# Order of transposes and left products in the levels of a block triangular inversion

## The chip, the cores and the metric
The kernel runs on one core of one Trainium2 chip. The metric is the device time of one execution in microseconds (us); the time before is the median of three runs. One further execution was taken with the hardware profiler, and all rows below come from it.

## The reference, cut to what matters
The program is a decoder trunk of two layers over 512 tokens of width 1024, in float32. The change concerns layer 0, whose mixer runs 4 gated DeltaNet heads and 8 RWKV-7 heads side by side. For each chunk of tokens the DeltaNet heads solve a unit lower triangular system:

```
a_mat = where(strict, beta * (k @ k.T) * decay, 0)
sol = triangular_solve(a_mat + eye, rhs, lower=True, unit_diagonal=True)
```

The RWKV heads are a token-by-token recurrence in the reference,

```
sa = einsum('bhvk,bhk->bhv', S, -kk_t)
S = S * w_t + outer(sa, kk_t * a_t) + outer(v_t, k_t)
```

and the kernel brings them into the same chunked form, with a triangular system of their own. Both kinds of head then need the inverse of (I + A) for a strictly lower triangular A, 12 heads in all. The rest of the trunk (projections, sparse attention, two MLPs, norms) is not touched.

## The kernel before, in words
The 512 tokens are taken in 4 tiles of 128 (`NT = 4`, loop variable `k`). For each tile all 12 inverses are built at once, in `LEVELS - 1 = 6` doubling levels. The heads stand in 6 pairs, and the pairs in two groups of three: group 0 and group 1. The running inverse is `Ti`. One level `lv` is made of these steps.

- GpSimd (`level_a`, L970) copies the blocks of A that the level needs into `Ac`, of which there are two sets, taken in turn. It may write the set of level lv once the left products of level lv-2 are done (semaphore `x_ready`; its third copy waits for group 1).
- TensorE (`level_x`, L1094) makes the left products `X = Ac' Ti` (L1101), 6 matmuls of 64 rows for each group. The trace records each of them twice, so that a group shows as x12 and a level as x24. It waits for `ac_in` and for `t_sb`, the inverse of the level before for this group.
- ScalarE (`level_u`, L1348) copies half of the columns of `Ti` into `Tc` for both groups. TensorE transposes these (L1109, 3 full-size transposes for each group) into banks 3 and 4, and ScalarE copies the result to `U` (L1351), group 0 and then group 1.
- VectorE (`level_x` of its own, L1481) multiplies X with a mask into `Xb`, group 0 and then group 1.
- TensorE (`level_y`, L1119) makes the second product `U Xb`, group 0 and then group 1, and VectorE (`level_t`, L1488) adds it to `Ti`.

Each engine runs its own list in the order written out by hand; there is no planner. In the first three tiles other work stands between `level_x` and `level_y` on TensorE, all of it for the next tile. Level 1 has `gates` and `cumulate` (L1017, L1025), level 2 `products` (L1044), levels 3 and 4 `scores` (L1065), level 5 `turn_nb` and `turn_kt` (L1005). More stands between one level's `level_y` and the next `level_x`. On VectorE the masked copy of group 1 is followed, in the same queue, by `gates`, `scaled`, `products` or `scores` (L1462, L1463, L1468), depending on the level. In the last tile nothing is inserted on TensorE between X and the second product; VectorE has `finished` (L1515, L1516) in levels 3 and 4, `states` in levels 1 and 2 and `gate_parts` in level 5, and ScalarE copies weights for the stage behind (L1658) in levels 3 to 5. ScalarE's `values` (L1324) stands behind U of level 2, and `level_a` of level 6 in the last tile is followed on GpSimd by `gated` (L945).

Before the first level of a tile `turn_a` and VectorE's `start_t` (L1474, L1475) set up `Ti`. After the sixth level `turn_t` (L1126) transposes it, and `recur` carries the state of the tile forward. In level 1 of the later tiles the transposes of group 0 and group 1 also wait for `s_done` and `o_done`, VectorE's last reads of banks 3 and 4 in the recurrence of the tile before.

Of the kernel before, what the change touches and what calls it, by code (L numbers as in the profile page):

```python
# [146 lines left out]
def program(nc, wstream, x, pos, params, consts, rows, out):  # L147
    with ExitStack() as ctx:
        sems = {}

        def sem(name):
            if name not in sems:
                sems[name] = ctx.enter_context(nc.semaphore(name))
            return sems[name]
# [719 lines left out]
        def half_of(m, lv, second):  # L874

            return m.rearrange("p q (m two b) -> p q m two b", two=2, b=1 << lv)[:, :, :, second, :]
# [4 lines left out]
        def as_half(m, lv):  # L881

            return m.rearrange("p (q m b) -> p q m b", q=m.shape[1] // 64, b=1 << lv)
# [11 lines left out]
        def even(n, lv, gr):  # L895

            return T_PER * n + (gr + 2 if lv == 0 else 3 + 2 * (lv - 1) + gr + 1)

        def event(n, lv, gr):
            return X_PER * n + 2 * (lv - 1) + gr + 1  # L900
# [101 lines left out]
        def chunk_pe(pe, z_products):  # L1002
# [91 lines left out]
            def level_x(n, lv):  # L1094
                for g in range(2):
                    pe.wait_ge(sem("ac_in"), A_PER * n + 3 * (lv - 1) + g + 2)
                    pe.wait_ge(sem("t_sb"), even(n, lv - 1, g))
                    for j in range(3):
                        for q in range(2):
                            pr, r = 3 * g + j, slice(64 * q, 64 * q + 64)  # L1100
                            ins = pe.matmul(as_half(bank[g][r, 64 * j:64 * j + 64], lv), Ac[:, lv % 2, pr, r], half_of(Ti[:, pr, q:q + 1], lv, 0),  # L1101
                                            start=True, stop=True)
                    ins.then_inc(sem("x_ready"), 1)
                for g in range(2):
                    pe.wait_ge(sem("tc_sb"), event(n, lv, g))
                    if lv == 1 and n:
                        pe.wait_ge(sem("o_done" if g else "s_done"), n)
                    for j in range(3):
                        ins = pe.transpose(bank[3 + g][:, j * P:(j + 1) * P], Tc[:, 3 * g + j, :], ident)  # L1109
                    ins.then_inc(sem("u_turned"), 1)  # L1110
# [121 lines left out]
            for k in range(NT):  # L1232
                ahead = k + 1 < NT
                turn_a(k)
                if k:
                    recur(k - 1)
                level_x(k, 1)
                if ahead:
                    gates(k + 1)
# [4 lines left out]
                if ahead:  # L1244
                    turn_v(k + 1)
                    turn_k(k + 1)
                level_x(k, 2)
                if ahead:
                    products(k + 1)
                level_y(k, 2)  # L1250
                level_x(k, 3)
                if ahead:
                    scores(k + 1, 0)
# [1427 lines left out]
```

## Time and profile before
| what | value |
|---|---|
| median of 3 runs | 1589.49 us (1587.09 to 1589.57) |
| profiled execution | 1591.32 us |
| its span, first to last instruction | 1589.5 us |
| mean granted TensorE clock | 0.974 of full speed |
| four inversions with their recurrences | about 252 to 428.8 us of the span |

In the rows, PE is TensorE, PEld its weight loads, DVE is VectorE, ACT ScalarE and POOL GpSimd. A line number such as L1101 is that of the kernel before. An arrow in square brackets names what ended the idle time ahead of a group, where the engine was idle. Starts are counted from the span's start. Matmuls are pipelined: one starts before the one ahead of it has ended, so a row's duration is from the first start to the last end.

### The profile page before, as it was taken

Reading aid. Unit: us, or ns where it says so; the run is one execution under the profiler, and the core shown is the slowest. Engines: PE = TensorE matmul, PEld = TensorE weight load, DVE = VectorE, ACT = ScalarE, POOL = GpSimd, SP = SyncE. Lnnn points to the kernel's source line nnn. Section 1 sums busy time; section 2 is a strip of 40 time slices with the busy share of each in tenths; the row PEclk is TensorE's granted clock in tenths of the full one; section 3 lists DMA queues with packets and bytes.
Section 4 is the critical chain, followed back from the end, with each engine's and each line's share of the span. In section 5 each row is a group of like instructions: output and inputs, shape, how many; then the busy total and the mean of one; then the engine's idle time right before and its main releaser. Section 6 shows DMA issues by size and latency. Waiting matters only on the chain.

```text
span 1589.5 us, 24886 instructions
## 1 busy us (share of the span) xinstructions
PE 1501.0 (94%) x9841; PEld 1243.3 (78%) x9841; DVE 841.4 (53%) x1393; ACT 669.3 (42%) x1153; POOL 90.4 (6%) x132
## 2 busy tenths in 40 slices
PE   6999998999999999999999977899979999999997
PEld 4776776787778888878888864888868888878886
DVE  4376646767675552244347344688747443234433
ACT  5544324535544442134335335676636442124421
POOL 0100013323300000000000000100000000000000
PEclk8999999999999999999999988899999999999999
DMA  6221200000152233322331313000041333323321
GB/s 221 80 80 66 87 7 15 2 2 2 55 186 80 93 95 104 107 80 93 114 112 54 114 46 106 2 2 2 2 133 53 90 97 106 98 75 94 118 80 53
DMA packets 32606, 119.36 MB, mean 75 GB/s; under 512 B 3697, under 2 KB 3825, under 8 KB 32497
## 3 DMA queue, kind: packets, MB, share of 16 engines
q1 hardware_dynamic: 29808, 108.84, 21.6%
q10 hardware_dynamic: 2688, 8.98, 1.6%
q8 instruction: 79, 1.29, 0.3%
q14 instruction: 31, 0.25, 0.0%
HBM read 115.71 MB, written 2.10 MB: 74 GB/s over the span
## 4 chain that ended last, share of the span: by engine, by line
PE 74%; DVE 9%; ACT 2%; issue 2%; ACTq 0%; DVEq 0%
PE bank L320 19%; PE bank L321 18%; PE bank L322 18%; PE bank L2395 2%; PE bank L2408 2%; PE bank L1119 2%; PE bank L2384 1%; PE bank L2235 1%; PE bank L2385 1%; PE bank L1101 1%; PE bank L1065 1%; DVE nmax L2465 1%; PE bank L1109 1%; PE bank L1005 1%; DVE ul_m L442 1%
## 5 line engine op out<-in xcount | busy, mean ns | idle before, releaser
L313 DVE TENSOR_TENSOR wl_m<-ring,wh_m 128x1024 fp32r<-128x1024 f32 x136 | 166.6, 1225 | 178.7 <-ACT wh_m L305 176.3
L305 ACT ACTIVATE wh_m<-ring 128x1024 fp32r<-128x1024 f32 x136 | 144.3, 1061 | 210.0 <-PE bank L322 207.3
L320 PE MATMUL bank<-uh_m,wh_m 128*128 128x512 f32 (+2 forms) x576 | 216.6, 376 | 3.5 <-DVE ffo L1929 1.9
L322 PE MATMUL bank<-uh_m,wl_m 128*128 128x512 f32 (+2 forms) x576 | 215.9, 375 | 0.0
L321 PE MATMUL bank<-ul_m,wh_m 128*128 128x512 f32 (+2 forms) x576 | 215.9, 375 | 0.0
L320 PE MATMUL bank<-wh_m,hh 128*128 128x512 f32 x448 | 174.4, 389 | 0.0
L321 PE MATMUL bank<-wl_m,hh 128*128 128x512 f32 x448 | 174.3, 389 | 0.0
L322 PE MATMUL bank<-wh_m,hl 128*128 128x512 f32 x448 | 174.3, 389 | 0.0
L1919 DVE TENSOR_TENSOR hraw<-hraw 128x512 f32<-128x512 f32 x64 | 44.3, 692 | 166.8 <-ACT hraw L1875 166.7
L1875 ACT ACTIVATE hraw<-bank 128x512 f32<-128x512 f32 x64 | 38.2, 598 | 215.2 <-PE bank L322 215.2
L320 PEld LDWEIGHTS bank<-uh_m,wh_m 128*128 128x128 f32 x576 | 108.7, 189 | 24.8 <-issue 2.7
L322 PEld LDWEIGHTS bank<-uh_m,wl_m 128*128 128x128 f32 x576 | 108.7, 189 | 19.6
L321 PEld LDWEIGHTS bank<-ul_m,wh_m 128*128 128x128 f32 x576 | 108.7, 189 | 19.5
L320 PEld LDWEIGHTS bank<-wh_m,hh 128*128 128x128 f32 x448 | 84.1, 188 | 17.7
L322 PEld LDWEIGHTS bank<-wh_m,hl 128*128 128x128 f32 x448 | 84.1, 188 | 17.5
L321 PEld LDWEIGHTS bank<-wl_m,hh 128*128 128x128 f32 x448 | 84.1, 188 | 17.4
L320 PE MATMUL bank<-uh,wh 128*128 128x512 f32 x216 | 88.2, 408 | 3.6 <-DVEq L260 3.6
L321 PE MATMUL bank<-ul,wh 128*128 128x512 f32 x216 | 86.0, 398 | 0.0
L322 PE MATMUL bank<-uh,wl 128*128 128x512 f32 x216 | 85.7, 397 | 0.0
L313 DVE TENSOR_TENSOR wl<-ring,wh 128x1024 fp32r<-128x1024 f32 x31 | 38.4, 1240 | 79.8 <-ACT wh L305 79.8
L2446 ACT ACTIVATE pb<-bank,nmax 128x128 f32<-128x128 f32 (+3 forms) x128 | 63.7, 527 | 12.9 <-DVE nmax L2465 12.1
L2465 DVE TENSOR_REDUCE nmax<-bank 128x1 f32<-128x128 f32 (+3 forms) x128 | 57.2, 485 | 18.5 <-PE bank L2386 17.1
(420 smaller groups left out, 2783.1 us busy)
## 6 DMA issues: line engine op xcount, KB each, us to landing
ring<-in_wstream_dram SPq DMA_DIRECT2D x200, 512.0 KB, 3.5
rowbuf<-in_rows_dram ACTq DMA_DIRECT2D x6, 512.0 KB, 3.9
xres<-in_x_dram SPq DMA_DIRECT2D x4, 512.0 KB, 6.8
xres<-in_x_dram ACTq DMA_DIRECT2D x1, 2048.0 KB, 10.1
out_dram<-xres ACTq DMA_DIRECT2D x4, 512.0 KB, 4.0
prerow<-in_rows_dram ACTq DMA_DIRECT2D x3, 512.0 KB, 4.9
con<-in_consts_dram SPq DMA_DIRECT2D x1, 869.5 KB, 13.4
par<-in_params_dram SPq DMA_DIRECT2D x1, 680.5 KB, 11.8
```

Source lines behind the costliest of these rows:

```text
L305: a.sig(a.e.activation(dn[2][:, c % RING, :], slot(c), ACT.Copy), sem("w_hi"), it * per + c + 1)
L313: v.sig(v.e.tensor_tensor(dn[3][:, c % RING, :], slot(c), dn[2][:, c % RING, :].bitcast(F32), ALU.subtract), sem("w_lo"), it * per + c + 1)
L320: pe.matmul(out, lh, rh, start=start, stop=False)
L321: pe.matmul(out, lh, rl, start=False, stop=False)
L322: return pe.matmul(out, ll, rh, start=False, stop=stop)
L1119: ins = pe.matmul(bank[3 * q + g][:, 64 * j:64 * j + 64], U[r, pr, :], Xb[r, pr, :], start=True, stop=True)
L1875: a.sig(e.activation(hraw[:, s % 2, :], bank[s % 4][:, :], ACT.Relu), sem("relu_done"), it * HF + (hb + s + 1))
L1919: v.sig(e.tensor_tensor(h, h, h, ALU.mult), sem("h_sq"), it * HF + (hb + s + 1))
L2395: ins = pe.transpose(bank[4 + i % 2][:, k * P:(k + 1) * P], pb[:, i, k * P:(k + 1) * P], ident)
L2408: ins = pe.matmul(bank[6 + b][r:r + 64, i * (HD + 1):(i + 1) * (HD + 1)], pT[:, g % 2, c:c + 64], vx[:, k, b, h % KG, :], start=(k == 0), ...
L2446: e.activation(pb[:, i, 0:w], s_of(i), ACT.Exp, bias=nmax[:, g % 2, i:i + 1]).then_inc(sem("p_sb"), 1)
L2465: e.tensor_reduce(nmax[:, g % 2, i:i + 1], s_of(i), AX.X, ALU.max, negate=True).then_inc(sem("s_max"), 1)
```

## The change
One line goes. The transposes of a group now stand in the same turn of the loop as its left products. The order on TensorE was X of group 0, X of group 1, transposes of group 0, transposes of group 1. It becomes X of group 0, transposes of group 0, X of group 1, transposes of group 1. All waits, operands and banks stay as they are, and no other engine's list changes.

```
@@ -1101,7 +1101,6 @@
                             ins = pe.matmul(as_half(bank[g][r, 64 * j:64 * j + 64], lv), Ac[:, lv % 2, pr, r], half_of(Ti[:, pr, q:q + 1], lv, 0),
                                             start=True, stop=True)
                     ins.then_inc(sem("x_ready"), 1)
-                for g in range(2):
                     pe.wait_ge(sem("tc_sb"), event(n, lv, g))
                     if lv == 1 and n:
                         pe.wait_ge(sem("o_done" if g else "s_done"), n)
```

## Rows read from the trace of the kernel before

**Rows 1.** The page, busy time of each engine (us, share of span, instructions).
```profile
PE 1501.0 (94%) x9841; PEld 1243.3 (78%) x9841; DVE 841.4 (53%) x1393; ACT 669.3 (42%) x1153; POOL 90.4 (6%) x132
```

**Rows 2.** Windows, last inversion: length, each engine's busy us, granted clock, DMA.
```profile
402.00:428.80 26.80, 23.23 (x347) 19.37 (x344) 20.87 (x51) 15.21 (x29) 10.97 (x17) 1.00 0.23 80
```

**Rows 3.** Timeline, third inversion, level 2, TensorE (start, us, engine, line, tiles).
```profile
360.78 0.92 PE L1101 MATMUL bank<-Ti,Ac 128*64 128x64 f32 x24
361.62 0.88 PE L1109 MATMUL bank<-con,Tc 128*128 128x128 f32 x6
362.34 1.03 PE L1044 MATMUL bank<-fT 128*128 128x256 f32 x4
363.62 1.13 PE L1044 MATMUL bank<-fT 128*128 128x256 f32 x4 [0.26 <-ACT fT L1324]
```

**Rows 4.** Timeline in narrow windows, TensorE, second inversion, around level 2.
```profile
307.10 0.49 PE L1005 MATMUL bank<-con,fT 128*128 128x128 f32 x3
307.52 0.28 PE L1101 MATMUL bank<-Ti,Ac 128*64 128x64 f32 x2
...
308.37 0.44 PE L1109 MATMUL bank<-con,Tc 128*128 128x128 f32 x2
```

**Rows 5.** Timeline, third inversion, level 5, TensorE and VectorE.
```profile
378.06 0.92 PE L1101 MATMUL bank<-Ti,Ac 128*64 128x64 f32 x24
...
379.00 0.61 DVE L1481 TENSOR_TENSOR Xb<-bank,con 128x192 f32<-128x192 f32 x2
...
379.53 1.27 DVE L1468 TENSOR_TENSOR xres<-bank,con 128x512 f32<-128x512 f32 x2
...
380.26 0.66 PE L1005 MATMUL bank<-con,aT 128*128 128x128 f32 x4 [0.47 <-DVE xres L1468]
```

**Rows 6.** Timeline, first inversion, level 3, TensorE and VectorE.
```profile
268.60 1.24 PE L1101 MATMUL bank<-Ti,Ac 128*64 128x64 f32 x24
...
269.87 0.36 DVE L1481 TENSOR_TENSOR Xb<-bank,con 128x192 f32<-128x192 f32 x1 [0.31 <-PE bank L1101]
...
271.22 0.70 PE L1065 MATMUL bank<-RA_odd,aT 64*128 64x256 f32 x4 [0.58 <-DVE Dn L1463]
```

**Rows 7.** Timeline, TensorE, level 1 of the first and of the third inversion.
```profile
253.34 0.91 PE L1101 MATMUL bank<-Ti,Ac 128*64 128x64 f32 x12 [0.42 <-DVE Ti L1475]
...
356.30 1.13 PE L1025 MATMUL bank<-con,lws 128*128 128x256 f32 x4 [0.76 <-DVE Sr L1564]
```

**Rows 8.** Timeline, third inversion, level 6, TensorE and ScalarE.
```profile
383.36 0.92 PE L1101 MATMUL bank<-Ti,Ac 128*64 128x64 f32 x24
...
384.79 0.87 ACT L1351 ACTIVATE U<-bank 128x384 f32<-128x384 f32 x2 [0.72 <-PE bank L1109]
...
385.42 1.56 PE L1119 MATMUL bank<-Xb,U 64*128 64x64 f32 x24 [0.34 <-ACT U L1351]
```

**Rows 9.** Timeline, last inversion, end of level 3 and level 4.
```profile
412.80 0.69 DVE L1516 TENSOR_TENSOR fT<-fT 128x512 f32<-128x512 f32 x1
...
414.56 1.17 PE L1101 MATMUL bank<-Ti,Ac 128*64 128x64 f32 x24 [0.20 <-DVE Ti L1488]
...
415.34 0.94 ACT L1348 ACTIVATE Tc<-Ti 128x384 f32<-128x384 f32 x2
...
415.77 0.36 DVE L1481 TENSOR_TENSOR Xb<-bank,con 128x192 f32<-128x192 f32 x1 [0.25 <-PE bank L1101]
415.92 0.96 PE L1109 MATMUL bank<-con,Tc 128*128 128x128 f32 x6 [0.18 <-ACT Tc L1348]
...
416.26 1.72 POOL L945 TENSOR_TENSOR fT<-fT,z 128x512 f32<-128x512 f32 x1
...
416.88 1.65 DVE L1516 TENSOR_TENSOR fT<-fT 128x512 f32<-128x512 f32 x1
```

**Rows 10.** Windows, level 3 of the second and of the third inversion; columns as rows 2.
```profile
313.10:322.70 9.60, 8.02 (x70) 6.90 (x70) 6.45 (x18) 4.03 (x8) 1.15 (x3) 0.69 0.01 2
366.30:373.10 6.80, 5.17 (x70) 4.53 (x70) 5.60 (x17) 3.67 (x8) 1.15 (x3) 1.00 0.00 1
```

More of the change, by code:

```diff
@@ L1103, in level_x @@
                     ins.then_inc(sem("x_ready"), 1)
-                for g in range(2):
                     pe.wait_ge(sem("tc_sb"), event(n, lv, g))
```

## The prediction

> **What bounds the kernel now.** I read the page's busy shares first, for the engine that is scarce. TensorE is busy 94% of the span [rows 1]; work removed from it shows, and so does work added. Then the windows over the last inversion, to see whether that holds inside the changed stage. All four inversions lie between 252.0 and 428.8 us, 176.8 us or 11% of the span, and the last one, the only one with little other work between its levels, has TensorE busy 23.2 of 26.8 us and VectorE 20.9 [rows 2]. So both are near full, and neither sets the pace alone. The question for each of the 24 levels (6 levels x 4 inversions) is what the second product (L1119) of the level waits for. I read that in the timeline, engine by engine, and found four kinds of level.
>
> **What the change does to TensorE's own queue.** The instructions are the same; their order is X0 X1 T0 T1 before and X0 T0 X1 T1 after (X = left product of a group, L1101, 12 recorded matmuls; T = 3 transposes, L1109). A level starts its first X at 360.78, its first T at 361.62 and the instruction behind the last T at 362.34: 0.84 + 0.72 = 1.56 us [rows 3]. What one change of kind costs is in narrow windows. The last transpose of an earlier helper starts 0.27 before its end at 307.59, so at 307.32, and X follows at 307.52: 0.20. The last X of the level ends at 361.70 and lasts 0.22, so it starts at 361.48, and T follows at 361.62: 0.15 with the rounding. The second transpose starts 0.17 behind the first (0.44 less 0.27), while six take 0.88, which leaves 0.11 between the others [rows 3, 4]. Both groups of X take 0.92 less 0.22 = 0.70 from first to last start, so one takes 0.35 (and 0.57 to its end). After the change: X0 0.35, switch 0.15, T0 0.17 + 0.11, switch 0.20, X1 0.35, switch 0.15, T1 0.17 + 0.11, next 0.11: 1.87. I count 0.30 more per level, for one more switch each way.
> Against the first X, the hand-overs then move thus: T0 starts at 0.50 and not 0.84, and its last one ends at 1.05 and not 1.40; X1 starts at 0.98 and not 0.40, and ends at 1.55 and not 0.92; T1 ends at 2.02 and not 1.72.
> The Trainium skill, page "TensorEngine Tiling (Array Packing)", section Key Properties, says that changing the tiling mode drains TensorE. X uses 64-row tiles and T the whole array, so it speaks against this change. A full drain would be the whole 0.22 behind X and 0.27 behind T; the rows show 0.15 and 0.20, less than that. By full drains the added pair would cost 0.14 more per level, and the sum below would be about 1 us larger.
>
> **The levels where TensorE has other work behind the transposes (15 of 24).** There the earlier T0 buys nothing, since U is waiting anyway, and the 0.30 or a wait in its place is paid.
> - Level 4 of inversions 1 to 3 and level 1 of the second run from X to the second product without a gap of their own: 4 x 0.30 = 1.2.
> - Level 5 of inversions 1 to 3: VectorE does the two masked copies Xb (L1481) at 379.00 and then, back to back, the score copies (L1468, 379.53), and TensorE's next transposes wait at 380.26 for the first of these [rows 5]. X starts at 378.06, so X1 now ends at 378.06 + 1.55 = 379.61 and the second Xb starts at 379.65, and not at 379.26: 3 x 0.39 = 1.2. The 0.30 lies inside it.
> - Level 2 of the second and third: the second half of the inserted products waits at 363.62 for a ScalarE copy (L1324) [rows 3]. ScalarE does U0, U1 and then this copy. U1 began right behind U0, at 1.82; now it begins at 2.05, behind T1: 2 x 0.23 = 0.5.
> - Level 3 of the first: the second Xb (269.87) is followed by VectorE's products, for which TensorE waits at 271.22 [rows 6]. X1 was at 269.27 there (the row's end 269.84 less 0.57), as it waited for its input. Now it stands behind T0, which itself waits for Tc until 269.15 or so: 269.15 + 0.28 + 0.20 = 269.63, which is 0.36 later. In the second and third inversion VectorE reaches this Xb only later than 1.55, so nothing.
> - Level 1 of the third: TensorE waits 0.76 us for VectorE's states at 356.30 [rows 7], which hides the 0.30. Level 2 of the first waits for VectorE's long scaling, which hides it too. If the cover is gone, each costs 0.30.
> - Level 1 of the first: X1 waits for its input at 253.34, with 0.42 idle before it [rows 7]; T0 now fills that. TensorE was at its lower clock there, where 0.3 earlier is worth half: a gain of 0.15.
> Sum: 1.2 + 1.2 + 0.5 + 0.36 - 0.15 = 3.1.
>
> **Level 6 of inversions 1 to 3, with nothing inserted.** Here the change does what one would wish. From X at 383.36, U0 is copied at 384.79 (in 0.49; both in 0.87, so U1 starts at 1.81) and the second product starts at 385.42, at 2.06, waiting for U [rows 8]. Now U0 starts at 1.08 and is ready at 1.57, with 0.15 to TensorE 1.72; but TensorE is only through with T1 at 1.75, and the switch makes it 1.95. The second half waits for U1 (2.05 + 0.49 + 0.15 = 2.69, before 2.76). What follows needs both: 3 x -0.07 = -0.2.
>
> **The last inversion.** Level 4 is the dear one. ScalarE is behind there with its weight copy, so Tc comes at 415.34 and T0 starts at 415.92, both before and after. Before, X1 had gone ahead of that wait; now it stands behind it: 415.92 + 0.28 + 0.20 = 416.40 and not about 415.16. The second Xb moves from 415.77 to about 417.04, and behind it in VectorE's queue stand L1515 and L1516 and then the result Ti, for which the next level waits [rows 9]. L1516 takes 1.65 there beside GpSimd's L945, and 0.69 without it [rows 9]. GpSimd's work hangs on the same X1 and moves along, so I take the full 1.27; if the two came apart it would be about 0.3. The ends are 0.3 and 1.3.
> The Trainium skill, page "GPSIMD Engine Reference", section 8, Key points, says that GpSimd's SBUF interfaces are shared with VectorE, with contention where VectorE's instruction has two SBUF inputs, as L1516 has. It bears on the same choice, for 1.27.
> The other five levels lie between about -0.2 (level 6 and level 1, by TensorE's earlier second product) and +0.1 (levels 2, 3 and 5, where VectorE has a job between Xb and Ti, which moves by up to 0.4 and has some slack); I take 0 together, with ends -0.8 and +0.8.
>
> **Sum.** 3.1 - 0.2 + 1.2 (level 4, rounded down by the drift of the others) = +4.1, say +4.0 us. GpSimd's Ac copies hang on X1 too, but are wanted two levels later, and move by less than they have. DMA carries nothing for this stage that is waited for, no transfer is moved past another, and what follows the inversions is one chain behind them, so the delay reaches the end. Bounds: without the GpSimd contention and with the last inversion's other levels at their best +2.2; at their worst, and with both covers gone, +5.4. The profiled run took 1591.3 us (span 1589.5 and 1.8 around it), 1.8 above the median of the runs, 1589.5. Own time: 1591.3 + 4.0 = 1595.3; for the median, 1589.5 + 4.0 = **1593.5**.
>
> **The rivals.**
> - *The clock (not slower).* TensorE's granted clock fell to 1.2 GHz in the second inversion's levels 3 and 4, behind a wait for VectorE. Level 3 took 9.60 us at a mean of 0.69, with TensorE idle for 1.58 of them, and the same level of the third inversion 6.80 at 1.00, idle for 1.63 [rows 10]: 2.8 for the level. That one fell and its twin did not says that it is decided by little. If shifting the work lets it stay up, 4.0 - 2.8 = +1.2: 1590.7. From 1.2 us more of savings on it would turn to faster than before. For it: everything after 269 us is displaced. Against: the wait is as long as before. 18%.
> - *The clock the other way.* The last inversion's level 4 now leaves TensorE idle about 0.9 us ahead of T0 and 1.7 ahead of the next X. A fall there at the price above: 4.0 + 2.8 = +6.8, 1596.3. 10%.
> - *The switches cost nothing more.* If the added weight loads slip under other work and the queue stays at 1.56 per level, the first kind of level pays 0 to 0.1, level 6 gains 0.35 three times, the last inversion gains 0.35 at two or three levels and loses 1.0 at level 4: -0.7, 1588.8. The rows speak against it, since each of the two switches that are there now costs its gap in all levels I looked at. 8%.
> - *Slack that I did not see* swallows the TensorE-bound losses, as it does in two levels of inversions 1 and 3: +1.5, 1591.0. 12%.
> The forecast has the remaining 52%.
>
> **How the numbers follow.** A change of 0.2% (3.2 us) is about what can be told from none. Slower by more: the forecast's own range 1592 to 1595 lies on both sides of 1592.7, so 0.42 of its 0.52, plus 0.10: 0.52, and a little for the other cases: 0.54. Faster by more, 1586.3 or less: only the clock together with free switches, 0.06. The rest, 0.40, is within. The range for 8 in 10: from the clock's case less the spread of the runs to the second clock case, 1589.4 to 1597.0.
>
> **What would show it.** In the changed profile, L1109 should come as two groups of 3 with X1 between, and X0 to the instruction behind T1 should take about 1.86 us in the third inversion's level 2. In level 5, the second Xb should start about 0.4 behind where it did against the level's first X, and the wait of the helper transposes (380.26) should grow with it. In the last inversion, X1 of level 4 should start behind T0 and level 5 about 1.3 late. In level 6 the second product should start near 1.95. Wrong would be: a queue of 1.56 per level; a level 4 of the last inversion that takes no longer; or a granted clock that falls at other places, which would carry more than all of the above.

## The result and the profile after

The change made the kernel slower: 1597.17 us median against 1589.49, five runs each, ratio 1.0051 with a 95% interval of 1.0036 to 1.0066. On another chip the kernel after came to 1596.55 against 1589.15 (1.0044, 1.0031 to 1.0057). The forecast was +4.0 us; the measured difference is +7.7 and +7.4. The time lies 0.2 us above the range, at nearly twice the forecast size. The profiled execution took 1596.5 us, its span 1594.5. The two profiles differ by less than the medians, 5.0 us by their spans, since each has falls of the clock of its own; the time is therefore followed level by level below.

The page's busy line answers to [rows 1]. TensorE has 7.9 us more of busy time for the same 9841 instructions.

```profile
PE 1508.9 (95%) x9841; PEld 1246.4 (78%) x9841; DVE 842.4 (53%) x1393; ACT 672.0 (42%) x1153; POOL 91.1 (6%) x132
```

The next rows are TensorE's timeline in level 2 of the third inversion. They answer to [rows 3]. (In the kernel after, line numbers behind L1103 are one lower: the transposes are L1108, the second product L1118, Xb L1480, Ti L1487, U L1350.)

```profile
355.95 0.57 PE L1101 MATMUL bank<-Ti,Ac 128*64 128x64 f32 x12
356.45 0.55 PE L1108 MATMUL bank<-con,Tc 128*128 128x128 f32 x3
356.93 0.57 PE L1101 MATMUL bank<-Ti,Ac 128*64 128x64 f32 x12
357.43 0.55 PE L1108 MATMUL bank<-con,Tc 128*128 128x128 f32 x3
357.81 1.03 PE L1044 MATMUL bank<-fT 128*128 128x256 f32 x4
359.04 1.13 PE L1044 MATMUL bank<-fT 128*128 128x256 f32 x4 [0.20 <-ACT fT L1323]
```

From the first X to the work behind the second transposes it is 357.81 - 355.95 = 1.86 us, where it was 1.56. X1 starts at 0.98 and T1 at 1.48 behind X0. The second half of the products, which waits for ScalarE, comes at 3.09 behind X0, where it came at 2.84.

Level 5 of the third inversion, VectorE and TensorE, against [rows 5]:

```profile
374.72 0.35 DVE L1480 TENSOR_TENSOR Xb<-bank,con 128x192 f32<-128x192 f32 x1
...
375.38 0.36 DVE L1480 TENSOR_TENSOR Xb<-bank,con 128x192 f32<-128x192 f32 x1 [0.31 <-PE bank L1101]
375.65 1.28 DVE L1467 TENSOR_TENSOR xres<-bank,con 128x512 f32<-128x512 f32 x2
...
376.39 0.66 PE L1005 MATMUL bank<-con,aT 128*128 128x128 f32 x4 [0.58 <-DVE xres L1467]
```

VectorE has a hole of 0.31 us between the two masked copies that it did not have, because X1 comes late. All behind it in its queue moves, and TensorE waits for the first score copy. The transposes start 2.60 us behind X0 (376.39 less 373.79), where it was 2.20.

Level 6 of the third inversion, against [rows 8]:

```profile
379.48 0.57 PE L1101 MATMUL bank<-Ti,Ac 128*64 128x64 f32 x12
...
380.56 0.49 ACT L1350 ACTIVATE U<-bank 128x384 f32<-128x384 f32 x1 [0.37 <-PE bank L1108]
...
381.43 1.29 PE L1118 MATMUL bank<-Xb,U 64*128 64x64 f32 x18
```

Here U comes 0.35 sooner, and the second product starts at 1.95 behind X, where it started at 2.06.

Level 4 of the last inversion, all engines, against [rows 9]:

```profile
410.90 0.57 PE L1101 MATMUL bank<-Ti,Ac 128*64 128x64 f32 x12 [0.62 <-DVE Ti L1487]
...
411.55 0.94 ACT L1347 ACTIVATE Tc<-Ti 128x384 f32<-128x384 f32 x2
...
412.13 0.55 PE L1108 MATMUL bank<-con,Tc 128*128 128x128 f32 x3 [0.66 <-ACT Tc L1347]
...
412.61 0.57 PE L1101 MATMUL bank<-Ti,Ac 128*64 128x64 f32 x12
...
413.22 0.36 DVE L1480 TENSOR_TENSOR Xb<-bank,con 128x192 f32<-128x192 f32 x1 [1.35 <-PE bank L1101]
...
413.72 1.71 POOL L945 TENSOR_TENSOR fT<-fT,z 128x512 f32<-128x512 f32 x1
...
414.33 1.65 DVE L1515 TENSOR_TENSOR fT<-fT 128x512 f32<-128x512 f32 x1
...
416.78 0.57 PE L1101 MATMUL bank<-Ti,Ac 128*64 128x64 f32 x12 [1.58 <-DVE Ti L1487]
```

X1 stands behind T0, which waits for ScalarE's Tc; VectorE waits 1.35 us for X1; GpSimd's L945 meets VectorE's L1515 as before, and the latter again takes 1.65. The level lasts 5.88 us, where it lasted 4.77. Its last row is the one to look at twice: TensorE stands idle for 1.58 us ahead of the next X. In the kernel before it was 0.64 at the same place:

```profile
419.33 0.89 PE L1101 MATMUL bank<-Ti,Ac 128*64 128x64 f32 x17 [0.64 <-DVE Ti L1488]
```

The windows of the kernel after show what came of that. First level 3 of the second inversion, against [rows 10], and then four windows of the last inversion: level 4, level 5, level 6, and the recurrence. The number behind the busy times is the granted clock.

```profile
310.89:317.66 6.77, 5.29 (x71) 4.45 (x71) 5.57 (x17) 3.75 (x8) 1.15 (x3) 1.00 0.01 2
```

```profile
410.90:416.78 5.88, 3.65 (x54) 2.99 (x55) 4.23 (x9) 3.54 (x7) 2.83 (x4) 1.00 0.00 0
416.78:422.37 5.59, 5.59 (x54) 4.61 (x54) 3.02 (x8) 3.25 (x6) 0.00 (x0) 0.57 0.01 3
422.37:429.60 7.23, 7.23 (x62) 6.14 (x61) 2.97 (x9) 1.66 (x4) 0.00 (x0) 0.50 0.00 1
429.60:447.10 17.50, 14.27 (x202) 13.10 (x201) 11.39 (x20) 8.91 (x20) 2.31 (x2) 0.95 0.05 6
```

The fall that the kernel before had in the second inversion is gone; it had reached into level 4, as this window of the kernel before shows (5.30 us, where that level takes 4.92 in the third inversion):

```profile
322.70:328.00 5.30, 5.30 (x72) 4.62 (x70) 3.42 (x10) 1.48 (x4) 2.94 (x5) 0.91 0.01 3
```

The other fall that is gone is in level 1 of the first inversion. Here is that level in the kernel before, and in only_l4, a kernel of the experiments that has the same order there but no fall:

```profile
252.01:262.34 10.33, 9.91 (x78) 8.71 (x78) 4.43 (x13) 6.38 (x16) 1.99 (x4) 0.67 0.01 2
251.48:259.24 7.76, 7.00 (x78) 6.11 (x78) 4.42 (x13) 6.22 (x16) 2.23 (x4) 1.00 0.01 2
```

In the last inversion it is the other way. Behind the longer level 4 the clock is granted at 0.50, 1.2 GHz, through levels 5 and 6, where the kernel before had 1.00.

The time from one level's first X to the next level's, in us, by the first starts of L1101 in each trace:

| level | 1 | 2 | 3 | 4 | 5 |
|---|---|---|---|---|---|
| third inversion, before | 8.73 | 5.61 | 6.76 | 4.92 | 5.29 |
| third inversion, after | 8.73 | 5.85 | 6.76 | 5.22 | 5.70 |
| last inversion, before | 4.61 | 3.76 | 4.14 | 4.77 | 4.01 |
| last inversion, after | 4.57 | 4.00 | 4.20 | 5.88 | 5.59 (low clock) |

### The profile page after: what moved, and what is told of

Read it like the earlier page. It is cut to its first block, busy times and chain, and to the rows that moved or that the text cites. A ratio compares the mean times of both kernels' runs of the same rounds, so it can differ in the third digit from the quotient of the medians.

```text
span 1594.5 us, 24886 instructions
## 1 busy us (share of the span) xinstructions
PE 1508.9 (95%) x9841; PEld 1246.4 (78%) x9841; DVE 842.4 (53%) x1393; ACT 672.0 (42%) x1153; POOL 91.1 (6%) x132
## 4 chain that ended last, share of the span: by engine, by line
PE 75%; DVE 8%; ACT 2%; issue 2%; ACTq 0%; DVEq 0%
PE bank L320 19%; PE bank L321 18%; PE bank L322 18%; PE bank L2394 2%; PE bank L2407 2%; PE bank L1118 2%; PE bank L1101 1%; PE bank L2383 1%; PE bank L2384 1%; PE bank L1108 1%; PE bank L2234 1%; PE bank L1065 1%; DVE nmax L2464 1%; PE bank L1005 1%; DVE ul_m L442 1%
```

## The experiments

Theory 1 is that queue order and waits make the whole difference. Theory 2 is that they make about half, and the fall of the clock in the last inversion the rest. Each median stands beside that of the kernel before, in runs on the same chip. The ratio can differ from that of the two medians, because executions of one kernel come in clumps a few us apart: beside only_l3 and l6_fill3, the kernel before has 11 executions from 1585.6 to 1589.2 us and 12 from 1590.8 to 1592.2, so its median of 1590.81 is the lowest of the upper clump. There the ratio is the better guide.

| kernel | median us | before us | ratio (95%) |
|---|---|---|---|
| only_l4 | 1594.10 | 1588.99 | 1.0031 (1.0017 to 1.0046) |
| first3 | 1590.01 | 1588.99 | 1.0007 (0.9999 to 1.0016) |
| not_l4 | 1590.56 | 1588.99 | 1.0006 (0.9996 to 1.0015) |
| filled | 1594.68 | 1588.99 | 1.0036 (1.0024 to 1.0048) |
| fill_front | 1595.70 | 1589.62 | 1.0037 (1.0021 to 1.0053) |
| fill_back | 1593.17 | 1589.62 | 1.0022 (1.0012 to 1.0031) |
| after_wlater | 1591.05 | 1589.62 | 1.0015 (1.0002 to 1.0027) |
| lv36 | 1587.87 | 1589.62 | 0.9991 (0.9980 to 1.0003) |
| after_again | 1596.55 | 1589.15 | 1.0044 (1.0031 to 1.0057) |
| fill_both | 1592.95 | 1589.15 | 1.0024 (1.0015 to 1.0032) |
| before_fill3 | 1587.62 | 1589.15 | 0.9989 (0.9980 to 0.9999) |
| lv36_wlater | 1590.24 | 1589.15 | 1.0002 (0.9989 to 1.0015) |
| only_l3 | 1589.48 | 1590.81 | 1.0000 (0.9991 to 1.0008) |
| l6_fill3 | 1587.28 | 1590.81 | 0.9987 (0.9978 to 0.9997) |

### Which levels carry it: only_l4, first3, not_l4

The three kernels choose the order by a condition; the transposes are a function `turn_u(n, lv, g)` with the waits of before.

```
+                    if COND:
+                        turn_u(n, lv, g)
+                if not (COND):
+                    turn_u(n, lv, 0)
+                    turn_u(n, lv, 1)
# only_l4: n == 3 and lv == 4    first3: n < 3    not_l4: not (n == 3 and lv == 4)
```

> The new order in one level only: level 4 of the last inversion; the other 23 levels keep the order of before. Theory 1 (queue and waits): the next level starts 1.1 us late, as after, and that is all: +1.1 us. Theory 2 (clock): the longer idle of TensorE in this level also pulls its granted clock down for the levels behind it, as in the profile after (about 6 us there), wherever it comes: +1.1 plus 3 to 6 = +4 to +7 us, with a stretch at 0.50 between about 418 and 435 us.

> The new order in the first three inversions only; the last keeps the order of before. Theory 1 and theory 2 alike: the levels grow as after (0.3 at TensorE-bound levels, 0.4 at level 5 and so on), +3.1 us, and no low clock in the last inversion. If the remainder of the measured 7.7 us came with the first three inversions, it would be +6 us or more.

> The new order in 23 levels; level 4 of the last inversion keeps the order of before. Theory 1 (queue and waits): +4.4 less 1.1 = +3.3 us by the schedule, and with the unexplained rest of the measured 7.7 still there about +6.6. Theory 2 (clock): the rest goes with this level, so +3.3 us, and the last inversion stays at the full clock.

One level out of 24 brings +5.1 us, two thirds of the whole. Taking that level back from the kernel after brings 6.1: each against its own runs of the kernel before, it is +7.7 with the level and +1.6 without. only_l4 was within theory 2. first3 and not_l4 missed: both theories gave them +3.1 to +3.3 by the schedule, and they came to +1.0 and +1.6. The windows behind level 4 (level 5, level 6 and the recurrence, up to the first product of the stage behind), of only_l4:

```profile
417.50:430.10 12.60, 12.48 (x113) 11.05 (x114) 6.02 (x17) 4.94 (x9) 0.00 (x0) 0.54 0.01 2
430.10:447.80 17.70, 14.48 (x203) 13.31 (x201) 11.40 (x19) 8.90 (x20) 2.31 (x2) 0.94 0.02 7
```

and of not_l4, ahead of them its level 4:

```profile
411.30:416.10 4.80, 3.62 (x55) 3.02 (x56) 4.33 (x9) 3.50 (x7) 2.76 (x4) 1.00 0.00 0
416.10:424.50 8.40, 7.84 (x112) 6.38 (x112) 5.53 (x17) 4.86 (x10) 0.00 (x0) 1.00 0.01 3
424.50:441.40 16.90, 13.64 (x202) 12.48 (x202) 11.75 (x20) 8.77 (x20) 2.31 (x2) 1.00 0.02 8
```

In the kernel after, from the first X of level 5 to the stage behind it was 5.59 + 7.23 + 17.50 = 30.3 us; here, in the same order of these levels, it is 25.3. So the low clock costs 5.0 us there. only_l4's own executions spread from 1588.8 to 1598.9; by these times, with the order of before ahead of level 4 the fall does not come each time. The ten of the kernel after lie between 1595.2 and 1597.3. The wait behind the second product is the same in only_l4 as in the kernel after:

```profile
417.55 1.13 PE L1109 MATMUL bank<-Ti,Ac 128*64 128x64 f32 x24 [1.57 <-DVE Ti L1494]
```

### Which wait sets off the fall: filled, fill_front, fill_back, fill_both

The kernel after, with matmuls of the identity into bank 7, which nobody reads at that time. In `turn_u` of group 0 and behind `level_y(k, 4)`:

```
+            def fill(x):
+                for _ in range(x):
+                    pe.matmul(bank[7][:, 0:P], ident, ident, start=True, stop=True)
...
+                if n == 3 and lv == 4 and g == 0:
+                    fill(FRONT)
...
                 level_y(k, 4)
+                if not ahead:
+                    fill(BACK)
# filled: 7 and 14    fill_front: 3 and 0    fill_back: 0 and 6    fill_both: 3 and 6
```

> The kernel after, with 21 small matmuls into an unread bank in the last inversion: 7 before the first transposes of level 4, where TensorE waits for ScalarE, and 14 behind its second product, where it waits for VectorE. Nothing waits for them. Theory 1 (queue and waits): nothing changes or it grows a little, +7.7 us. Theory 2 (clock): the stretch at 0.50 in the last inversion is gone, and the time is that of the schedule alone, about +4.4 us.

> The kernel after, with 3 unread matmuls (about 0.7 us) only ahead of the first transposes of level 4 of the last inversion, where TensorE waits for ScalarE's Tc. The longer idle, 1.9 us behind the second product, stays. If the first wait sets off the clock's fall, the time goes to about +3 us over before (1592). If the second does, or both together, it stays at after's 1597.

> The kernel after, with 6 unread matmuls (about 1.4 us) only behind the second product of level 4 of the last inversion, where TensorE waits 1.9 us for VectorE. If this wait sets off the fall, about 1592; if the first does, 1597. The schedule alone, without any fall there, is not_l4's 1590.6 plus 1.1 = 1591.7 us.

> The kernel after, with 3 unread matmuls ahead of the first transposes and 6 behind the second product of level 4 of the last inversion. fill_back alone took off 4 us. If the second wait alone sets off the fall: the same, 1593. If the first wait has a share: 1591.7, the schedule's own time.

In filled I had sized the matmuls at half of what they take. The 14 behind the second product, TensorE's timeline, took 3.39 us and held up the next level:

```profile
416.71 3.39 PE L1096 MATMUL bank<-con 128*128 128x128 f32 x28
```

Level 4 lasts 8.44 us there, 2.56 more than in the kernel after, and yet the kernel is 5.7 us above before and not 7.7; the 2.56 and this 2.0 make 4.6, near the 5.0 of the clock. With the right size, in fill_back, they fit the wait: here are the first X of the next level, and the windows of level 4, of levels 5 and 6, and behind.

```profile
415.54 1.60 PE L1096 MATMUL bank<-con 128*128 128x128 f32 x12
417.19 0.57 PE L1113 MATMUL bank<-Ti,Ac 128*64 128x64 f32 x12
```

```profile
411.30:417.19 5.89, 5.19 (x67) 4.42 (x67) 4.24 (x9) 3.54 (x7) 2.82 (x4) 1.00 0.00 0
417.19:425.56 8.37, 7.84 (x112) 6.38 (x112) 5.50 (x17) 4.83 (x9) 0.00 (x0) 1.00 0.01 3
425.56:442.50 16.94, 13.64 (x203) 12.48 (x203) 11.78 (x20) 8.79 (x20) 2.31 (x2) 1.00 0.02 8
```

Level 4 is as long as in the kernel after (5.89), with TensorE busy 5.19 of it and not 3.65, and the clock stays at 1.00: 25.3 us from the first X of level 5 to the stage behind, as in not_l4. In fill_front, with TensorE busy 4.31, the clock falls as in the kernel after. Here are the wait behind the second product, and the window of levels 5 and 6:

```profile
416.53 0.57 PE L1115 MATMUL bank<-Ti,Ac 128*64 128x64 f32 x12 [1.58 <-DVE Ti L1500]
```

```profile
416.53:429.52 12.99, 12.99 (x114) 10.90 (x115) 6.00 (x17) 4.89 (x10) 0.00 (x0) 0.52 0.01 2
```

So the fall needs the wait behind the second product, 1.58 us by its row: with that wait filled it is gone, and the wait ahead of T0 does not bring it by itself. That wait is not enough by itself either, as only_l4 shows. fill_both is no better than fill_back (+3.8 and +3.6 us against before, on two chips), so the first wait adds nothing that can be seen once the second is filled. Both were expected at 1591.7 to 1593; fill_back's 1593.17 is 1.5 above what the levels and not_l4 give, within its interval.

### What makes level 4 long: after_wlater

ScalarE's three weight copies stand one level later in its list.

```
-                if not ahead:
-                    weight_hi(a, C_OUT0, 0)
                 level_u(k, 4)
                 if not ahead:
-                    weight_hi(a, C_OUT0, 1)
+                    weight_hi(a, C_OUT0, 0)
...
                 level_u(k, 6)
+                if not ahead:
+                    weight_hi(a, C_OUT0, 2)
```

> The kernel after, with ScalarE's three weight copies of the last inversion one level later (behind level 4, 5 and 6 of its list and not 3, 4 and 5), so that Tc of level 4 is not late. If level 4 is dear because the first transposes wait for a late Tc with X1 queued behind them, its 5.88 us go to about 4.8, no idle is left for the clock to fall in, and the time is not_l4's, 1590.6 (+1.6 over before). If level 4 is dear for another reason, it stays near 1597.

The median, 1591.05, is near the expected 1590.6, but in part by luck: level 4 lasts 5.18 us and not 4.8, and the ratio gives +2.4 us and not +1.6. Timeline of that level, TensorE, VectorE and GpSimd:

```profile
410.61 0.55 PE L1099 MATMUL bank<-con,Tc 128*128 128x128 f32 x3
...
411.70 0.36 DVE L1487 TENSOR_TENSOR Xb<-bank,con 128x192 f32<-128x192 f32 x1 [0.65 <-PE bank L1109]
...
412.81 1.65 DVE L1522 TENSOR_TENSOR fT<-fT 128x512 f32<-128x512 f32 x1
...
415.26 0.36 PE L1109 MATMUL bank<-Ti,Ac 128*64 128x64 f32 x5 [1.58 <-DVE Ti L1494]
```

The window of that level has TensorE busy 3.60 of 5.18 us:

```profile
410.08:415.26 5.18, 3.60 (x54) 3.00 (x55) 4.23 (x9) 2.92 (x6) 2.82 (x4) 1.00 0.00 0
```

T0 is no longer late, which gives back 0.7 of the 1.1 us. The other 0.4 is X1 behind T0: the second Xb still starts 1.62 us behind X0 and pushes VectorE's two jobs. My 4.8 had left that out. TensorE still waits 1.58 us, and the clock still fell in the profiled execution (levels 5 and 6 took 13.04 us). By their times it fell in about 5 of the 12 (1593.0 to 1594.9, the others 1588.1 to 1591.1). So the same wait, with the first one gone, has the fall behind it only in some executions.

### The first three inversions: lv36, before_fill3, only_l3, l6_fill3, and lv36_wlater

first3 and not_l4 came out only 1.0 and 1.6 us above before, while their levels grow by 2.7 us. The kernel before loses time there now and then to a fall of the clock behind level 3 [rows 10]. Four of these five kernels ask whether the new order prevents it; lv36_wlater also asks whether the later weight copies help. lv36 has the condition `lv == 6 or (lv == 3 and n in (1, 2))`, only_l3 the second half of it, and lv36_wlater is lv36 with the later weight copies. before_fill3 is the kernel before with matmuls into bank 5 ahead of the scores:

```
+            def fill(x, n):
+                pe.wait_ge(sem("kdt_sb"), n + 1)
+                for _ in range(x):
+                    pe.matmul(bank[5][:, 0:P], ident, ident, start=True, stop=True)
...
+                if k in (1, 2):
+                    fill(5, k + 1)
                 if ahead:
                     scores(k + 1, 0)
```

and l6_fill3 has these and the new order in level 6.

> The new order only where it costs nothing by the traces: level 6 of all inversions, and level 3 of the second and third, ahead of the wait in which the clock fell in the kernel before. By the schedule -0.2 to -0.4 us. If the new order ahead of that wait is also what kept the clock up in the second and third inversion of after, first3 and not_l4, another 1.4 us or so goes: 1587.3, against 1588.7 if it has nothing to do with it.

> The kernel before, with 5 unread matmuls (about 1.15 us) in level 3 of the second and third inversion, where TensorE waits 1.6 us for VectorE's products. If falls of the clock behind this wait are what the new order took away in the first three inversions (first3 and not_l4 came out at +1.0 and +1.6 us, with 2.7 and 3.0 us more by their levels), the time goes 1 to 2 us below before, with no run in which level 3 takes 9.6. If not, it stays within 0.3 us of before.

> The new order only in level 3 of the second and third inversion, where it moves nothing by the levels' times (6.76 us in either order at the full clock). If the new order ahead of this wait keeps the clock up, 1.4 us or so below before, as with the added matmuls of before_fill3 (-1.5), and no run with a fall in level 3. If it does not, and first3 and not_l4 owe their lower time to something else, within 0.4 us of before.

> The new order only in level 6 of all inversions, and the 5 unread matmuls of before_fill3 in level 3 of the second and third. By the schedule level 6 gives 0.04 three times and 0.3 in the last inversion, 0.4 in all; with the clock kept up behind level 3 another 1.5: 1.9 us below before. If the clock's share is not real, -0.4.

> The new order only in level 6 of all inversions and in level 3 of the second and third, and ScalarE's weight copies of the last inversion one level later. Against lv36 (1587.9): Tc of level 4 comes 0.7 us sooner, but VectorE's L1515 and L1516 bound that level, so 0 to -0.5 us: 1587.5. If the later weight copies delay what follows the last inversion, +1 us or more.

before_fill3 came out as expected, 1.5 us below before, with an interval that ends just under 1. Its matmuls stand in the wait, and the scores start when VectorE is done (TensorE, level 3 of the second inversion):

```profile
314.73 1.28 PE L1097 MATMUL bank<-con 128*128 128x128 f32 x10
316.35 0.70 PE L1065 MATMUL bank<-RA_even,aT 64*128 64x256 f32 x4 [0.34 <-DVE Dn L1470]
```

only_l3 came out as its second case had it, ratio 1.0000. In its profile level 3 of the third inversion lasts 9.50 us at a mean clock of 0.70, in the new order:

```profile
360.22:369.72 9.50, 8.02 (x70) 6.73 (x71) 6.46 (x18) 4.12 (x8) 1.14 (x3) 0.70 0.00 1
```

So the new order of level 3 does not by itself hold the clock up. lv36 is 1.8 us lower, but its interval takes in 1, and only_l3 speaks against its reason. lv36_wlater missed its 1587.5 and shows nothing: its executions spread from 1584.9 to 1595.0, and the profiled one has falls in more than one inversion. l6_fill3 is below before, 0.9987 (0.9978 to 0.9997), which is 2.1 us where 1.9 was expected, and so below both kernels of the case. Its median is the lowest of all, but before_fill3 (1587.62) was measured on another chip, and 0.3 us does not tell the two apart. The gain is that of the added matmuls within what can be measured; level 6 alone was not run.

## Why the prediction was off by half

Its steps for queue and waits held closely.

- *The queue.* 1.87 us was forecast for X0 to the instruction behind T1, 1.86 was measured; T0, X1 and T1 start at 0.50, 0.98 and 1.48. No full drain, as the rows of before had it.
- *Levels with other work behind.* Forecast +0.30 for level 4 (4.92 to 5.22, right), +0.39 for level 5 (0.41), +0.23 for level 2 (0.24 to 0.25), +0.36 for level 3 of the first inversion (5.89 to 6.21, 0.32), 0 for the covered levels (0.00 to 0.05). One was off: level 1 of the first inversion, forecast at -0.15 on the ground that TensorE was at its lower clock there, has full clock in the kernel after and gains 0.32 (7.76 in only_l4, 7.44 after). Level 6: -0.07 forecast, -0.04 measured. Over the first three inversions, from the first X to the first X of the last, not_l4 takes 147.01 us. only_l4, in the old order, takes 147.55, of which a fall in the third inversion is 3.24, so 144.31: +2.70. The forecast was 3.1 - 0.2 = +2.9.
- *The last inversion.* Level 4: +1.2 forecast, +1.11 measured. The other five levels: 0 forecast. From the first X to the copy of the transposed result it is 25.90 us before and 25.89 in not_l4: 0, as a sum of losses (level 2 takes 4.00 and not 3.76) and gains that cancel, as the forecast had them.
- *The sum of these* is 2.70 + 0 + 1.11 = +3.8 us, where +4.0 was forecast. fill_back, which is the kernel after without the last fall, measures 1.0022 (1.0012 to 1.0031), +3.5 us; the interval is 1.9 to 4.9 us, so this fits the 3.8 but is no close check of it.

The step that failed is the rival "the clock the other way". It named the place and the cause, that level 4 of the last inversion "now leaves TensorE idle about 0.9 us ahead of T0 and 1.7 ahead of the next X". But it had 10%, and the price of one level at the low clock, 2.8 us, and the sum behind the forecast had no term for the clock at all. The fall is in both profiled executions of the kernel after, and all ten timed ones lie above 1595. It cost 5.0 us. Two things were mis-sized. The fall of [rows 10] had cost more than its level 3: level 4 behind it lost 0.4 too, 3.2 in all. And the new fall lasted twice as long. By the windows' mean clocks the fall of the kernel before comes to about 7 us at half clock (0.69 over 9.60 us and 0.91 over 5.30), the new one to about 14 (0.57 over 5.59, 0.50 over 7.23 and 0.95 over 17.50): it held through levels 5 and 6, the transposes of the result and the start of the recurrence. Why it held twice as long is not shown.

The trace of before bore on the odds too: of two twin waits of 1.6 us one had a fall behind it, which speaks for more than 10%. What decides it stays open. It is not the length of the wait: in the kernel after, in only_l4 and in after_wlater it is 1.57 to 1.58 us, and by the times the fall came in all ten executions of the first and only in some of the others. It is not the idle time of TensorE in the level either: that is 1.58 us both in fill_front (5.89 less 4.31), where all seven executions took 1594.8 or more, and in after_wlater (5.18 less 3.60).

The rival "the clock, not slower" was half right. In the profile after the fall of the second inversion is gone, and first3 and not_l4 are some 1.1 to 1.7 us better than their levels. With 3.8 + 5.0 = 8.8 by the traces and 7.4 to 7.7 measured, the kernel after has a like 1.1 to 1.4 to its credit. Where that comes from is argued, not shown. Falls behind level 3 cost the kernel before about as much (before_fill3: -1.5). That the new order of the first three inversions prevents them fits the profiles: with the new order in all their levels 8 of 9 profiled executions have no fall behind level 3, with the old order in the other levels and no added matmuls 1 of 5 has none. By which of its levels it would do so stays open; only_l3 speaks against the order of level 3 alone. A rival stands beside it: the fall in level 1 of the first inversion. It cost the profiled execution of the kernel before 2.6 us (10.33 less 7.76), and the profiles of 4 of the 7 kernels with the old order in that level have one like it; with the new order there, 1 of 9 has a shorter one. In the kernel before the clock is at 0.50 from the level's first X on, so the order within the level cannot have brought that fall. No run tests what did.

## What to carry to other kernels

Before an instruction is moved ahead of another in an in-order queue, ask for each instance what it waits for there: an early transfer that waits for a late producer holds up everything behind it, and one such level of 24 made two thirds of this loss. Where a step lengthens a wait of TensorE, give a fall of its clock a term of its own, and price it over all levels that it can reach, not over one: the two falls measured here cost 3.2 and 5.0 us and lasted about 7 and 14. A test for it is cheap: unread matmuls sized to fit the wait.

## What the runs showed of the hardware

TensorE's granted clock fell to 1.2 GHz behind a wait of 1.58 us in the middle of a busy stage, and was at 0.57 and 0.50 in the next two windows, 12.8 us together, though TensorE was busy in all of them. A wait of the same length in other kernels, or elsewhere in the same one, had a fall behind it in some executions and not in others. Unread matmuls in that wait kept the clock at 1.00 (fill_back). One more switch each way between the products of 64 rows and full-size transposes cost TensorE 0.30 us (1.86 and not 1.56 us for a level's X and transposes). From start to start a switch took 0.15 us one way and 0.20 the other, less than the length of the instruction ahead of it (0.22 and 0.27). A matmul of the identity, 128 by 128 in float32, is recorded as two and took about 0.23 us (14 of them in 3.39 us), twice one transpose (0.11).
